# One place of its own for every column part of the gate's result, in an eight-core encoder layer

## The chip, the cores and the metric

The kernel runs on the 8 cores of one Trainium2 chip (cores 0 to 3 on one die, 4 to 7 on the other). The metric is the device time of the slowest core in microseconds (us). Engines are named as in the profile: PE (TensorE matmul), PEld (its weight load), DVE (VectorE), ACT (ScalarE), POOL (GpSimd) and SP (SyncE, which here only issues DMAs).

## The reference, cut to what matters

One encoder layer on 256 tokens of width 4096, in float32: windowed attention with a gated output projection, and then the per-layer embedding, which is the end of the kernel and the part that the change touches.

```python
def per_layer_embed(x, p_i, norm_g, w_gate, w_proj):
    gate = jax.nn.sigmoid((rms_norm(x, norm_g) @ w_gate).astype(jnp.float32))
    return x + (p_i @ w_proj) * gate.astype(x.dtype)
```

## The kernel before

Each core owns 64 tokens and half of the 4096 output columns, so 2048 columns of the result. All weights stream once through the chip's memory into a ring in SBUF (`raw_w`, 11264 columns of float32 for 128 partitions). The stream is cut into 456 units, mostly of 1024 columns (512 KB) or more. Every unit goes through the same four steps, each on one engine and in the order of the units:

- SP issues its load (L323). The load waits until the unit that lay at its place in the ring has been used by DVE (`lo_done`).
- ACT copies it to a rounded high part, `w_hi` (L417), when the load has landed. `w_hi` and `w_lo` are rings of 5120 columns, so a copy also waits for the products of the unit that it overwrites.
- DVE subtracts the high part from the raw weights, which gives the low part `w_lo` (L583).
- PE multiplies high and low part into the sums in PSUM.

Everything else is written by hand into this stream: each engine's program is a loop over the units, and small steps stand behind the unit at which they are due.

The last stage is the gate, x1 @ w_gate, in three passes over the 32 row blocks of w_gate, each with its own columns. The first pass makes 1024 columns (32 units of 1024 columns, four matmuls a unit, L765 and L766), the second 512 (16 units, each of two row blocks, four matmuls), and the third 512 (12 units of two row blocks with six matmuls each, L850 to L852, and then 8 units of one row block, 512 columns, three matmuls). I number the units of the third pass 1 to 20; 1 to 12 are the double ones.

The results are made in five pieces: 0 and 1 (512 columns each, from the first pass), 2 (512 columns, second pass), 3 and 4 (256 columns each, third pass). All go through the tile `gs`, which has two places of 512 columns, used in turn: pieces 0, 2 and 4 in the one, 1 and 3 in the other. In the profile `gs`, like its neighbours `low`, `pj` and `x1`, is part of a large tile with the name `over_aT`. A piece's steps:

- `gate_low` (L512, ACT) copies the half of the sum that lies in the lower partitions to `low`. For pieces 0 and 1 it stands behind unit 2 of the second pass, for piece 2 behind unit 2 of the third.
- `gate_sum` (L712, DVE) adds it to the other half and writes `gs`. It stands one unit later, so for piece 2 behind unit 3 of the third pass. For piece 2 it first waits (L711) until the store of piece 0 has landed (`stored`).
- `gate_sigmoid` (L520, ACT) stands behind unit 5 and works in place.
- POOL multiplies with the projection `pj` (L406) and adds `x1` (L408), in place.
- `store` (L310, SP) sends the piece to `out`. The stores of pieces 0 and 1 stand in SP's program behind the issue of the load of unit 9 of the third pass; those of the pieces 2, 3 and 4 behind the last load. All loads and stores go through the one queue of SP.

Pieces 3 and 4 are the end of the kernel: when all products are done, ACT waits until the place is stored (L575), applies the sigmoid from PSUM (L576), DVE multiplies and adds (L754, L758), and SP stores.

Of the kernel before, what the change touches and what calls it, by code (L numbers as in the profile page):

```python
# [19 lines left out]
ALU = mybir.AluOpType  # L20
ACT = mybir.ActivationFunctionType
# [16 lines left out]
OWN = SEQ * COL_HALVES // CORES  # L38
# [107 lines left out]
def encoder_layer(nc, xT, w_a, w_b, w_out, w_gate, w_proj, pT, g1T, g2T, q_gT, k_gT, sink, key_pos, own_pos, out):  # L146
    ctx = ExitStack()
    with ctx:
# [3 lines left out]
        def sem(name):  # L152
            return ctx.enter_context(nc.semaphore(name))

        def sb_over(name, cols):

            with ExitStack() as under:
                return under.enter_context(nc.sbuf_tensor(name, [P, cols], F32))
# [5 lines left out]
        over = sb_over("over_aT", KT * T_COLS)  # L164
# [6 lines left out]
        x1S = aT[:, :, :].rearrange("q k c -> q (k c)")[:, 0:KT * 2 * OWN].rearrange("q (k s t) -> q k s t", k=KT, s=2)  # L171
        x1, pj = over[0:OWN, 4096:8192], over[0:OWN, 8192:10240]
        low = over[0:OWN, 10240:12288].rearrange("q (b n) -> q b n", b=4)
        gs = over[0:OWN, 12288:13312].rearrange("q (b n) -> q b n", b=2)
        xg = over[:, 13312:14336].rearrange("q (c j t) -> q c j t", c=2, t=OWN)
        x1_junk = over[0:OWN, 14336:16384].rearrange("q (b n) -> q b n", b=4)

# [35 lines left out]
        ss1, ms1, r1 = p_raw[0:OWN, 0, 0:BLOCKS], p_raw[0:OWN, 1, 0:1], p_raw[0:OWN, 1, 8:9]  # L213

        ps = ctx.enter_context(nc.psum_tensor("ps", [P, 8, N], F32))
# [26 lines left out]
        pj_low, pj_ready = sem("pj_low"), sem("pj_ready")  # L242
        g_low, g_sum, g_sig, g_mul, g_out = (sem("g_low"), sem("g_sum"), sem("g_sig"), sem("g_mul"), sem("g_out"))

        stored = [sem("stored_even"), sem("stored_odd")]

        def raw(u):
            return raw_w[:, RAW_AT[u]:RAW_AT[u] + UNITS[u].cols]
# [10 lines left out]
        TOP, BOTTOM = slice(0, OWN), slice(OWN, P)  # L259
# [15 lines left out]
        def gate_part_of(u):  # L275
            for part in range(2):
                i = u - FIRST["gate", part + 1]
                if 0 <= i < 12:
                    return part, i
            return None, None  # L280

        PIECE_NO = {}
# [7 lines left out]
        @block.sync  # L290
        def _(sp):
            def source(unit):
                if unit.kind == "a":
                    return w_a[unit.part, unit.kt]
                if unit.kind == "b":
                    return w_b[unit.part, unit.kt]
                if unit.kind == "out":
                    return w_out[unit.part, unit.kt, unit.sub]
                if unit.kind == "proj":
                    return w_proj[unit.sub, unit.kt]  # L300
                if unit.part == 0:
                    return w_gate[unit.kt]
                block_of = w_gate[KT + (unit.part - 1) * KT // 2 + unit.kt // 2]
                return block_of[:, unit.kt % 2 * N:unit.kt % 2 * N + unit.cols]

            def store(piece):
                n = PIECE_NO[piece]
                _, lo, hi, col = piece
                sp.wait_ge(g_out, n + 1)
                sp.dma_start(out[:, col:col + hi - lo], gs[:, n % 2, 0:hi - lo]).then_inc(stored[n % 2], 16)  # L310

            for u, unit in enumerate(UNITS):
                if unit.kind == "a" and unit.part == 0:
                    kt = unit.kt
                    if kt >= X_RING:

                        sp.wait_ge(x_lo, kt - X_RING + 1)
                        sp.wait_ge(x_squared, kt - X_RING + 1)
                        sp.wait_ge(x_kept, kt - X_RING + 1)
                    sp.dma_start(x_st[:, kt % X_RING, :], xT[kt]).then_inc(x_in[kt % X_RING], 16)  # L320
                if RAW_AFTER[u] > 0:
                    sp.wait_ge(lo_done, RAW_AFTER[u])
                sp.dma_start(raw(u), source(unit)).then_inc(raw_in[u % RAW_SEMS], 16)  # L323
                if u == FIRST["gate", 1] + STORE_AFTER:
                    for piece in PIECES[0]:
                        store(piece)
            for piece in PIECES[1] + PIECES[2]:
                store(piece)
            for half in range(2):
                sp.wait_ge(stored[half], 16 * len(range(half, len(PIECE_NO), 2)))  # L330


        @block.gpsimd
        def _(pool):
# [66 lines left out]
            for piece in PIECES[0] + PIECES[1]:  # L401
                n = PIECE_NO[piece]
                _, lo, hi, col = piece
                part = gs[:, n % 2, 0:hi - lo]
                pool.wait_ge(g_sig, n + 1)
                pool.tensor_tensor(part, part, pj[:, col:col + hi - lo], ALU.mult).then_inc(g_mul, 1)  # L406
                pool.wait_ge(g_mul, n + 1)
                pool.tensor_tensor(part, part, x1[:, col:col + hi - lo], ALU.add).then_inc(g_out, 1)  # L408
# [3 lines left out]
        def _(act):  # L412
# [100 lines left out]

            def gate_sigmoid(piece):
                n = PIECE_NO[piece]
                _, lo, hi_, _ = piece
                act.wait_ge(r1_ready, 1)
                act.wait_ge(g_sum, n + 1)
                part = gs[:, n % 2, 0:hi_ - lo]
                nc.scalar.activation(part, part, ACT.Sigmoid, scale=r1).then_inc(g_sig, 1)  # L520

            act.dma_start(g1[:, :], g1T).then_inc(g1_in, 16)
# [18 lines left out]
            for u, unit in enumerate(UNITS):  # L541
                if unit.kind == "a" and unit.part == 0:
                    token_hi(unit.kt)
                hi(u)
                if u % 2 == 0:
                    small_load(u // 2 - SMALL_AT // 2)
                if u == SMALL_USED:
                    act.wait_ge(vec_in, 64)
                    act.wait_ge(p_in, 16)
                    nc.scalar.activation(pS[:, :, 0, :], p_raw[:, :, :], ACT.Copy).then_inc(p_hi, 1)  # L550
                p, i = phase_of(u)
                if p is not None:
                    attention(p, i, u - i)
                for c, i in x1_parts_of(u):
                    x1_out(c, i)
                b = u - FIRST["proj", 0] - 6
                if 0 <= b < 4:
                    act.wait_ge(unit_done, FIRST["proj", 0] + 2 * PLE_T)
                    act.wait_ge(x1_ready, BLOCKS)
                    nc.scalar.activation(low[:, b, :], ps[BOTTOM, (6, 7, 4, 5)[b], :], ACT.Copy).then_inc(pj_low, 1)  # L560
                part, i = gate_part_of(u)
                if i == 1:
                    for k, piece in enumerate(PIECES[part]):
                        if part == 0 and k == 0:
                            act.wait_ge(pj_ready, 4)
                        gate_low(piece, u - i)
                elif i == 4:
                    for piece in PIECES[part]:
                        gate_sigmoid(piece)
            act.wait_ge(unit_done, len(UNITS))  # L570
            for piece in PIECES[2]:
                n = PIECE_NO[piece]
                bank, lo, hi_, _ = piece

                act.wait_ge(stored[n % 2], 16 * (n // 2))  # L575
                nc.scalar.activation(gs[:, n % 2, 0:hi_ - lo], ps[TOP, bank, lo:hi_], ACT.Sigmoid, scale=r1).then_inc(g_sig, 1)  # L576


        @block.vector
        def _(dve):  # L580
# [124 lines left out]

            def gate_sum(piece):
                n = PIECE_NO[piece]
                bank, lo_, hi_, _ = piece
                dve.wait_ge(g_low, n + 1)
                if n >= 2:  # L710
                    dve.wait_ge(stored[n % 2], 16 * (n // 2))  # L711
                nc.vector.tensor_tensor(gs[:, n % 2, 0:hi_ - lo_], ps[TOP, bank, lo_:hi_], low[:, n % 2, 0:hi_ - lo_], ALU.add)\  # L712
                  .then_inc(g_sum, 1)


# [5 lines left out]
            for u, unit in enumerate(UNITS):  # L721
# [15 lines left out]
                b = u - FIRST["proj", 0] - 7  # L737
# [4 lines left out]
                part, i = gate_part_of(u)  # L742
# [4 lines left out]
            for piece in PIECES[2]:  # L747
                n = PIECE_NO[piece]
                _, lo_, hi_, col = piece
                part = gs[:, n % 2, 0:hi_ - lo_]  # L750
                if n == PIECE_NO[PIECES[2][0]]:
                    dve.wait_ge(g_out, n)
                dve.wait_ge(g_sig, n + 1)
                nc.vector.tensor_tensor(part, part, pj[:, col:col + hi_ - lo_], ALU.mult).then_inc(g_mul, 1)  # L754

                dve.wait_ge(g_out, n)
                dve.wait_ge(g_mul, n + 1)
                nc.vector.tensor_tensor(part, part, x1[:, col:col + hi_ - lo_], ALU.add).then_inc(g_out, 1)  # L758
# [247 lines left out]
```

## Time and profile before

| | |
|---|---|
| median of the runs shown | 874.49 us (two runs, 872.3 and 876.67) |
| the profiled execution | 872.2 us |
| its span, first to last instruction, slowest core (core 5) | 870.3 us |
| spans of the eight cores | 864.3 to 870.3 us |
| granted TensorE clock, mean of the cores | 0.968 to 0.978 |

The span is what the trace covers; the profiled execution took 1.9 us more than that. A row of a timeline gives start and length in us from the start of the span; in brackets stands how long the engine had been idle and what ended that. Instructions of one kind that follow one another closely are one row, with their count behind the x.

### The profile page before, as it was taken

What the parts mean: (1) busy time and instruction counts of PE and PEld (TensorE: products, weight loads), DVE (VectorE), ACT (ScalarE), POOL (GpSimd) and SP (SyncE); (2) the same over time, 40 slices, a digit from 0 to 9 for tenths busy, and PEclk for the clock granted to TensorE, in tenths of its full rate; (3) what the DMA queues carried; (4) which work ended last, traced back from release to release, by engine and by line L of the source; (5) the groups of instructions that cost most, each with busy time, mean ns of one, the idle gap of its engine ahead of it and who ended that gap; (6) DMA issues with size and microseconds to landing.
All of it is one profiled execution on the core that took longest, in us unless ns stands there. A gap on an engine that the chain in (4) does not pass through costs nothing.

```text
span 870.3 us, 8535 instructions; the slowest of 8 cores (864.3 to 870.3 us)
## 1 busy us (share of the span) xinstructions
PE 723.1 (83%) x2886; PEld 503.7 (58%) x2886; DVE 715.2 (82%) x686; ACT 609.9 (70%) x693; POOL 251.4 (29%) x189
## 2 busy tenths in 40 slices
PE   4867888899999889899899898888887688777757
PEld 3545555687676677676666676565564454444424
DVE  5879999888888878888878888888887698878955
ACT  4556666786776866777876877877876686767754
POOL 2545777255041082041092021081300000010412
PEclk9999999899999999999999999999899999999888
DMA  8999999999999999999999999999999999999980
GB/s 259 312 290 329 321 330 325 330 333 332 327 338 331 331 325 330 332 327 336 321 335 330 327 334 331 329 330 325 333 326 325 320 334 320 336 323 330 328 281 26
DMA packets 71868, 276.07 MB, mean 317 GB/s; under 512 B 8784, under 2 KB 13264, under 8 KB 71824
## 3 DMA queue, kind: packets, MB, share of 16 engines
q1 hardware_dynamic: 70672, 275.28, 96.3%
q10 hardware_dynamic: 1152, 0.24, 0.3%
q8 instruction: 23, 0.38, 0.2%
q14 instruction: 21, 0.17, 0.1%
HBM read 274.97 MB, written 0.52 MB: 317 GB/s over the span
## 4 chain that ended last, share of the span: by engine, by line
DMA 60%; DVE 24%; ACT 8%; PE 6%; issue 2%; SPq 0%; ACTq 0%; DVEq 0%
DMA raw_w<-in_w_b 37%; DVE w_lo L583 20%; DMA raw_w<-in_w_out 14%; DMA raw_w<-in_w_gate 7%; ACT w_hi L417 7%; DMA out<-over_aT 2%; PE ps L765 1%; PE ps L766 1%; DVE aT L587 1%; PE ps L850 1%; PE ps L852 1%; PE ps L851 1%; DVE aT L589 1%; DVE zs L617 0%; DVE qs L612 0%
## 5 line engine op out<-in xcount | busy, mean ns | idle before, releaser
L583 DVE TENSOR_TENSOR w_lo<-raw_w,w_hi 128x1024 fp32r<-128x1024 f32 (+1 forms) x456 | 631.1, 1409 | 130.6 <-ACT w_hi L417 128.4
L417 ACT ACTIVATE w_hi<-raw_w 128x1024 fp32r<-128x1024 f32 (+1 forms) x456 | 529.3, 1170 | 235.4 <-DMA raw_w<-in_w_b 124.0
L765 PE MATMUL ps<-w_hi,aT 128*128 128x512 f32 x608 | 255.1, 420 | 51.2 <-DVE w_lo L583 43.4
L766 PE MATMUL ps<-w_lo,aT 128*128 128x512 f32 x608 | 241.6, 397 | 0.0
L765 PEld LDWEIGHTS ps<-w_hi,aT 128*128 128x128 f32 x608 | 115.7, 190 | 124.0 <-DVE w_lo L583 94.4
L765 PE MATMUL ps<-w_hi,goS 128*128 128x512 f32 x256 | 115.4, 451 | 41.6 <-DVE w_lo L583 38.4
L775 PE MATMUL ps<-w_hi,aT 128*128 128x512 f32 x256 | 108.0, 422 | 38.2 <-DVE w_lo L583 34.6
L766 PEld LDWEIGHTS ps<-w_lo,aT 128*128 128x128 f32 x608 | 116.2, 191 | 20.5
L766 PE MATMUL ps<-w_lo,goS 128*128 128x512 f32 x256 | 104.9, 410 | 0.0
L776 PE MATMUL ps<-w_lo,aT 128*128 128x512 f32 x256 | 101.5, 396 | 0.0
L777 PE MATMUL ps<-w_hi,aT 128*128 128x512 f32 x256 | 101.4, 396 | 0.0
L765 PEld LDWEIGHTS ps<-w_hi,goS 128*128 128x128 f32 x256 | 50.3, 197 | 87.7 <-DVE w_lo L583 76.4
L775 PEld LDWEIGHTS ps<-w_hi,aT 128*128 128x128 f32 x256 | 48.8, 191 | 70.8 <-issue 45.5
L777 PEld LDWEIGHTS ps<-w_hi,aT 128*128 128x128 f32 x256 | 48.9, 191 | 11.1
L766 PEld LDWEIGHTS ps<-w_lo,goS 128*128 128x128 f32 x256 | 50.9, 199 | 7.5
L776 PEld LDWEIGHTS ps<-w_lo,aT 128*128 128x128 f32 x256 | 49.0, 192 | 7.8
L387 POOL TENSOR_TENSOR zs<-zs,qs 128x512 f32<-128x512 f32 x4 | 5.2, 1292 | 141.7 <-ACT qs L477 141.7
L364 POOL TENSOR_TENSOR rstd<-ss,mhalf 128x8 f32<-128x8 f32 x4 | 8.9, 2224 | 117.8 <-DVE ss L635 117.8
L352 POOL TENSOR_TENSOR over_P<-over_P 128x256 f32<-128x256 f32 x31 | 41.5, 1338 | 2.4
L398 POOL TENSOR_TENSOR p_raw<-p_raw,mhalf 64x1 f32<-64x1 f32 x1 | 3.8, 3760 | 119.4 <-DVE p_raw L704 119.4
L349 POOL TENSOR_TENSOR over_P<-S 128x256 f32<-128x256 f32 x31 | 33.5, 1080 | 0.0
L345 POOL COPY xo<-S 128x64 f32<-128x64 f32 x32 | 15.2, 475 | 60.3 <-DMA S<-in_xT 60.3
(123 smaller groups left out, 511.1 us busy)
## 6 DMA issues: line engine op xcount, KB each, us to landing
raw_w<-in_w_b SPq DMA_DIRECT2D x128, 768.0 KB, 12.5
raw_w<-in_w_a SPq DMA_DIRECT2D x128, 512.0 KB, 12.8
raw_w<-in_w_out SPq DMA_DIRECT2D x128, 512.0 KB, 14.9
raw_w<-in_w_gate SPq DMA_DIRECT2D x60, 512.0 KB, 15.2
S<-in_xT SPq DMA_DIRECT2D x32, 128.0 KB, 13.4
raw_w<-in_w_proj SPq DMA_DIRECT2D x4, 512.0 KB, 14.6
raw_w<-in_w_gate SPq DMA_DIRECT2D x8, 256.0 KB, 9.7
out<-over_aT SPq DMA_DIRECT2D x3, 128.0 KB, 15.2
```

The lines of the kernel that those rows point to most:

```text
L345: pool.tensor_copy(xo[:, kt, :], x_in_slot[:, 0:OWN]).then_inc(x_kept, 1)
L349: pool.tensor_tensor(x_sq[:, kt % 2, :], x_in_slot, x_in_slot, ALU.mult).then_inc(x_squared, 1)
L352: pool.tensor_tensor(sq_sum, sq_sum, x_sq[:, kt % 2, :], ALU.add).then_inc(own_squares, 1)
L364: pool.tensor_tensor(rstd[:, :], ss[:, :], mhalf[:, :], ALU.pow).then_inc(rstd_ready, 1)
L417: nc.scalar.activation(split(w_hi, u), raw(u), ACT.Copy).then_inc(hi_done, 1)
L583: nc.vector.tensor_tensor(split(w_lo, u), raw(u), split(w_hi, u).bitcast(F32), ALU.subtract).then_inc(lo_done, 1)
L587: nc.vector.scalar_tensor_tensor(aT_rest[:, kt, :], x_st[:, kt % X_RING, :], g1[:, kt:kt + 1], aT_top[:, kt, :].bitcast(F32), ALU.mult, AL ...
L765: nc.tensor.matmul(ps[:, bank, :], stationary, split(w_hi, u, col, N), start=first, stop=False)
L766: return nc.tensor.matmul(ps[:, bank, :], stationary, split(w_lo, u, col, N), start=False, stop=last)
L775: nc.tensor.matmul(ps[:, t, :], top, whi, start=kt == 0, stop=False)
L776: nc.tensor.matmul(ps[:, t, :], top, wlo, start=False, stop=False)
L777: nc.tensor.matmul(ps[:, t, :], rest, whi, start=False, stop=kt == KT - 1)
```

## The change

`gs` becomes one row of 2048 columns, in a part of the large tile that is free by then (the columns from 16384 on, instead of 12288), and each piece is written, worked on and stored at its own columns. So no piece overwrites another one. The two waits for stores go, DVE's in `gate_sum` and ACT's before the last sigmoids; the two semaphores `stored` become one, for which only the end of SP's program waits. No instruction other than these waits is added, removed or moved.

```diff
-        gs = over[0:OWN, 12288:13312].rearrange("q (b n) -> q b n", b=2)
+        gs = over[0:OWN, 16384:18432]
...
-                sp.dma_start(out[:, col:col + hi - lo], gs[:, n % 2, 0:hi - lo]).then_inc(stored[n % 2], 16)
+                sp.dma_start(out[:, col:col + hi - lo], gs[:, col:col + hi - lo]).then_inc(stored, 16)
...
-            for half in range(2):
-                sp.wait_ge(stored[half], 16 * len(range(half, len(PIECE_NO), 2)))
+            sp.wait_ge(stored, 16 * len(PIECE_NO))
...
-                part = gs[:, n % 2, 0:hi - lo]
+                part = gs[:, col:col + hi - lo]
...
-                act.wait_ge(stored[n % 2], 16 * (n // 2))
-                nc.scalar.activation(gs[:, n % 2, 0:hi_ - lo], ps[TOP, bank, lo:hi_], ACT.Sigmoid, scale=r1).then_inc(g_sig, 1)
+                bank, lo, hi_, col = piece
+                nc.scalar.activation(gs[:, col:col + hi_ - lo], ps[TOP, bank, lo:hi_], ACT.Sigmoid, scale=r1).then_inc(g_sig, 1)
...
                 dve.wait_ge(g_low, n + 1)
-                if n >= 2:
-                    dve.wait_ge(stored[n % 2], 16 * (n // 2))
-                nc.vector.tensor_tensor(gs[:, n % 2, 0:hi_ - lo_], ps[TOP, bank, lo_:hi_], low[:, n % 2, 0:hi_ - lo_], ALU.add)\
+                nc.vector.tensor_tensor(gs[:, col:col + hi_ - lo_], ps[TOP, bank, lo_:hi_], low[:, n % 2, 0:hi_ - lo_], ALU.add)\
                   .then_inc(g_sum, 1)
```

## Rows read from the trace of the kernel before

**Rows 1.** Spans and mean granted clock of the cores
```profile
core 4: 864.3 us, clock 0.978
core 5: 870.3 us, clock 0.973
```

**Rows 2.** The page, the chain that ended last, by line
```profile
DMA raw_w<-in_w_b 37%; DVE w_lo L583 20%; DMA raw_w<-in_w_out 14%; DMA raw_w<-in_w_gate 7%; ACT w_hi L417 7%; DMA out<-over_aT 2%; PE ps L765 1%; PE ps L766 1%; DVE aT L587 1%; PE ps L850 1%; PE ps L852 1%; PE ps L851 1%; DVE aT L589 1%; DVE zs L617 0%; DVE qs L612 0%
```

**Rows 3.** The same chain in order of time, the end: start, us, what
```profile
827.17 15.62 DMA out<-over_aT
...
842.88 0.68 DVE over_aT L712
...
844.75 0.69 PE ps L850
...
865.59 0.48 ACT over_aT L576
```

**Rows 4.** What engines waited for from 830 to 866: total, times, longest
```profile
PE ps L850 <- DVE w_lo L583: 9.2, 2, 8.9
DVE over_aT L712 <- DMA out<-over_aT: 8.7, 1, 8.7
```

**Rows 5.** Busy time by stretch: PE, PEld, DVE, ACT, POOL, PE's granted clock, DMA share, GB/s
```profile
750.00:790.00 40.00, 30.05 (x108) 17.40 (x108) 32.60 (x32) 28.84 (x33) 3.76 (x1) 1.00 1.00 328
811.00:816.40 5.40, 3.54 (x12) 2.02 (x12) 5.38 (x4) 4.11 (x5) 5.32 (x3) 1.00 0.99 344
816.40:823.00 6.60, 6.00 (x12) 3.81 (x13) 6.60 (x5) 4.37 (x5) 3.53 (x2) 0.50 0.99 322
...
844.70:850.50 5.80, 5.75 (x14) 3.11 (x15) 5.67 (x5) 3.86 (x5) 5.80 (x1) 0.50 0.58 199
850.50:865.60 15.10, 15.05 (x66) 8.53 (x64) 9.13 (x11) 7.55 (x12) 3.17 (x2) 1.00 0.05 12
```

**Rows 6.** DVE's and ACT's timeline around the wait, 830 to 845
```profile
832.92 1.23 DVE L583 TENSOR_TENSOR w_lo<-raw_w,w_hi 128x1024 fp32r<-128x1024 f32 x1 [0.60 <-ACT w_hi L417]
...
830.97 0.58 ACT L512 ACTIVATE over_aT<-ps 64x512 f32<-64x512 f32 x1
...
833.52 1.06 ACT L417 ACTIVATE w_hi<-raw_w 128x1024 fp32r<-128x1024 f32 x1 [0.63 <-DMA raw_w<-in_w_gate]
835.78 1.06 ACT L417 ACTIVATE w_hi<-raw_w 128x1024 fp32r<-128x1024 f32 x1 [1.20 <-DMA raw_w<-in_w_gate]
843.65 0.72 ACT L520 ACTIVATE over_aT<-over_aT,p_raw 64x512 f32<-64x512 f32 x1 [6.81 <-DVE over_aT L712]
```

**Rows 7.** Landing of loads (L323): third pass's units 6 and 7, and unit 20
```profile
L323 SPq DMA_DIRECT2D raw_w<-in_w_gate x2: 328/328/328, 823.4 to 824.5; - x2
...
DMA to landing us min/median/max: 14.6/14.9/15.1
...
L323 SPq DMA_DIRECT2D raw_w<-in_w_gate x1: 428/428/428, 846.2 to 846.2; - x1
...
DMA to landing us min/median/max: 5.8/5.8/5.8
```

**Rows 8.** DVE's subtract and POOL's timeline, 811 to 854
```profile
814.35 2.30 DVE L583 TENSOR_TENSOR w_lo<-raw_w,w_hi 128x1024 fp32r<-128x1024 f32 x1
...
813.42 2.15 POOL L408 TENSOR_TENSOR over_aT<-over_aT 64x512 f32<-64x512 f32 x1
...
844.45 7.07 POOL L406 TENSOR_TENSOR over_aT<-over_aT 64x512 f32<-64x512 f32 x1 [24.45 <-ACT over_aT L520]
851.60 2.15 POOL L408 TENSOR_TENSOR over_aT<-over_aT 64x512 f32<-64x512 f32 x1
```

**Rows 9.** PE's timeline, the last matmul of the third pass
```profile
865.15 0.40 PE L852 MATMUL ps<-w_hi,aT 128*64 128x512 f32 x1
```

**Rows 10.** Issues of the stores on SP (L310) and their landing
```profile
L310 SPq DMA_DIRECT2D out<-over_aT x5: 466/473/662, 827.2 to 868.0; - x5
...
DMA to landing us min/median/max: 1.9/2.2/15.6
```

More of the change, by code:

```diff
@@ L243, in encoder_layer @@
         g_low, g_sum, g_sig, g_mul, g_out = (sem("g_low"), sem("g_sum"), sem("g_sig"), sem("g_mul"), sem("g_out"))
-        stored = [sem("stored_even"), sem("stored_odd")]
+        stored = sem("stored")
         def raw(u):
@@ L515, in gate_sigmoid @@
                 n = PIECE_NO[piece]
-                _, lo, hi_, _ = piece
+                _, lo, hi_, col = piece
                 act.wait_ge(r1_ready, 1)
                 act.wait_ge(g_sum, n + 1)
-                part = gs[:, n % 2, 0:hi_ - lo]
+                part = gs[:, col:col + hi_ - lo]
                 nc.scalar.activation(part, part, ACT.Sigmoid, scale=r1).then_inc(g_sig, 1)
@@ L572, in _ @@
                 n = PIECE_NO[piece]
-                bank, lo, hi_, _ = piece
-                act.wait_ge(stored[n % 2], 16 * (n // 2))
-                nc.scalar.activation(gs[:, n % 2, 0:hi_ - lo], ps[TOP, bank, lo:hi_], ACT.Sigmoid, scale=r1).then_inc(g_sig, 1)
+                bank, lo, hi_, col = piece
+                nc.scalar.activation(gs[:, col:col + hi_ - lo], ps[TOP, bank, lo:hi_], ACT.Sigmoid, scale=r1).then_inc(g_sig, 1)
         @block.vector
@@ L707, in gate_sum @@
                 n = PIECE_NO[piece]
-                bank, lo_, hi_, _ = piece
+                bank, lo_, hi_, col = piece
                 dve.wait_ge(g_low, n + 1)
-                if n >= 2:
-                    dve.wait_ge(stored[n % 2], 16 * (n // 2))
-                nc.vector.tensor_tensor(gs[:, n % 2, 0:hi_ - lo_], ps[TOP, bank, lo_:hi_], low[:, n % 2, 0:hi_ - lo_], ALU.add)\
+                nc.vector.tensor_tensor(gs[:, col:col + hi_ - lo_], ps[TOP, bank, lo_:hi_], low[:, n % 2, 0:hi_ - lo_], ALU.add)\
                   .then_inc(g_sum, 1)
@@ L749, in _ @@
                 _, lo_, hi_, col = piece
-                part = gs[:, n % 2, 0:hi_ - lo_]
+                part = gs[:, col:col + hi_ - lo_]
                 if n == PIECE_NO[PIECES[2][0]]:
```

## The prediction

> **What bounds the kernel now.** I read the spans of the cores first: core 5 is the slowest, core 4 ends 6.0 us earlier [rows 1]. Then the chain that ended last: over the whole span it is loads of weights with DVE's subtracts between them; the store `out<-over_aT` has only 2% of it [rows 2]. So the change can pay only in that 2% and in what follows from it. Third, the end of this chain in order of time. It enters the store of piece 0 at 827.17 and stays in it for 15.62 us; DVE's sum of piece 2 follows at 842.88, PE's products from 844.75, and then PE alone carries the chain until ACT's sigmoid at 865.59 [rows 3]. Fourth, the waits: DVE stood 8.7 us for this store, and PE 8.9 us in one piece for DVE [rows 4]. The store was that late because it lay in SP's one queue behind some ten loads; a store with nothing ahead of it lands in 1.9 to 2.2 us [rows 10]. Fifth, the stretches: after the stop PE works without a gap, first at a granted clock of 0.50, the lower of its two levels (1.2 GHz; 844.70 to 850.50, 14 matmuls), then at 1.00 (2.4 GHz; 850.50 to 865.60, 66 matmuls in 15.10 us, or 0.229 us each), while DMA has almost nothing left to do (share 0.05) [rows 5].
>
> **What goes.** DVE finished the subtract of unit 3 at 834.15 (832.92 + 1.23) [rows 6] and could have added piece 2 then: ACT's copy to `low` was done at 831.55 (830.97 + 0.58) [rows 6], PE's sum before it. Without the wait the sum runs at 834.15 to 834.83 (0.68 as in [rows 3]). The saving is not the 8.7 us by itself, and not that plus the time at half clock: I follow each stream from 834.15 to see what is late next.
>
> **Loads.** The loads of the units up to 16 don't feel the stop; that of unit 17 is the first that waits for unit 4's subtract, by its place in the ring. Unit 4's high part was ready at 834.58 and unit 5's at 836.84 (starts 833.52 and 835.78, 1.06 each) [rows 6]; these loads were under way before the stop. Unit 6 was issued at 823.4 and landed 14.6 us later, at 838.0; unit 7 at 824.5 and 15.1 later, at 839.6 [rows 7]. Units 17 to 20 were issued after the stop, the last at 846.2, landing 5.8 us later at 852.0 [rows 7]. They will be issued some 6 us sooner. I give them nothing for it: they stand behind the same loads in the same queue, so I leave 852.0 as the last landing. From there: copy at half of 1.06 plus its fixed part, some 0.65, subtract as much, three matmuls of 0.229 and the last one's length, 0.40 [rows 9]: 854.3. This is a floor under the end of the products, not the forecast.
>
> **DVE, ACT and POOL.** Unit 4's subtract runs 834.83 to 836.0, unit 5's 836.9 to 838.1. ACT's sigmoid of piece 2 stands behind unit 5's copy, so 836.84 plus 0.72 [rows 6] is 837.6, and POOL's two operations of the piece start there instead of at 844.45 [rows 8]. Now they lie beside DVE's subtracts in a stretch that counts. How this ends the trace shows both ways: with POOL's L408 beside it a subtract took 2.30 us, not 1.23, so 1.1 more, and POOL's L406 at 844.45 took 7.07 us while DVE ran one subtract after the other [rows 8]. I take the first, 1.1 us for each of the two operations. The first of them falls mostly into DVE's own pause before unit 6 (838.1 to 839.1, when its copy is done), the second between the subtracts of units 6 and 7. So unit 6 is ready at about 840.4, and unit 7, whose copy ends at 840.7, at 842.7 instead of 841.9. From both sides: nothing, if all hides in pauses, or 2 x 1.1.
>
> By the Trainium skill (SBUF — State Buffer, Who interferes with whom), VectorE with two SBUF inputs and GpSimd exclude one another for a whole instruction, and the later one blocks fully. By that rule each of POOL's operations would hold DVE for its full 2.2 us, unit 7 would be ready at 844.9 and the products would end 2.2 us later than below. The trace agrees that one blocks the other, but shows 1.1 us for each, so the sum stays with the row.
>
> **PE.** Units 4, 5 and 6 take 6 x 0.229 = 1.37 us each from when they are ready, and are done by 841.9. From unit 7 on there are 6 double units and 8 single ones, 36 + 24 = 60 matmuls, 13.7 us. DVE needs 1.23 us for a later unit [rows 6], less than 1.37, and had fallen behind its loads by then, so PE becomes the last stream: 842.75 + 13.7 + 0.2 = 856.6. That is 2.3 us behind the floor of the loads, so a moderate delay of loads costs nothing. Without POOL's delay it would be 855.8.
>
> **The end.** From PE's last matmul (start 865.15, length 0.40 [rows 9]) to the end of the span it is 870.3 - 865.55 = 4.75 us, and it does not change: ACT's wait before L576 was fulfilled long before: POOL was through with piece 2 at 853.75 (851.60 + 2.15) [rows 8] and its store takes 2.2 us (the median of [rows 10]). DVE's last products need POOL's piece 2, done by about 843 (by 850 if POOL is held off as at 844.45). SP's program only has one wait fewer at its end, some tenths at most. Nothing before 834 changes: pieces 0 and 1 never waited.
>
> **The sum.** 865.55 - 856.6 = 9.0 us off core 5. Another core than core 5 may then come last, so I count 8.8: 872.2 of the profiled execution becomes 863.4. The median of the two runs shown is 874.49, as one of them took 876.67; the lower agrees with the profiled one. I expect the same spread around the new value and take 864.5.
>
> **Rivals.**
>
> *All of the stop comes back* (chance 0.10). If the last loads do land earlier and POOL's work hides, PE could run almost without a gap from 834.2, with 26 row blocks or 78 matmuls: 17.9 us, to 852.1. Gain 13.4, time 858.8. Against it: units 6 and 7 land at 838.0 and 839.6 whatever DVE does [rows 7]. It is the bound of what this change can give.
>
> *Part of the stretch stays at half clock* (0.14). PE's clock was granted at 0.50 from 816.4 to 823.0, after a stretch (811 to 816.4) in which PE got 12 matmuls, with DVE slowed by POOL; and in the stop's wake [rows 5]. The same pair, DVE and POOL, now meets at 838 to 842, while PE gets 18 matmuls in 6.7 us. For: the likeness of the situation. Against: from 750 to 790 PE got 108 matmuls in 40 us, 2.7 a microsecond as here, at 1.00 throughout [rows 5]. Price: a stretch of 6.6 us at 0.50 costs half of it, 3.3; gain 5.5, time 867.
>
> *The last loads are late* (0.09). All cores now pull without the pause that they had together. If the last load lands at 856 instead of 852, the products end at 858.3: gain 7, time 865. It must be late by over 2.3 us to cost anything, which is how much I allow for in the range.
>
> *Slower: the half clock does not let go* (0.03). Place: PE from unit 6 (840.45) to the end, 66 matmuls. At 14 in 5.80 us [rows 5] they take 27.3 us, to 867.8, 2.3 behind today: time 874.5. It decides at about 18 us of half clock, where the gain of 9 is used up. Against: the two stretches at 0.50 shown ended at 823.0 and at 850.5, each while PE was working nearly without a pause [rows 5].
>
> The Trainium skill (TensorE: Matmul & The Clock Gate, HAM oscillation) tells of a kernel that went back to the low clock at every step, because each step's matmuls were shorter than the wait for its next load. By that rule this end, fed by loads, would be the slower case. The stretch from 750 to 790, where PE was fed by loads too, speaks against it, and the one after 811 for it.
>
> *The change doesn't do what it says* (0.03). Another wait stands right behind the one removed, for `low`, whose copy would have to be late; the trace has it ended at 831.55 [rows 6], so I see no way but one unseen: time unchanged, 872 to 874.
>
> **How the numbers follow.** The forecast, a gain of 7 to 11 us, gets the rest, 0.61, and 864.5. The range reaches from the bound of the gain (858.8) to the half-clock rival at the upper run of today's spread: 859.0 to 870.5. About what a measurement of this kernel can tell from no change is 2%, or 17.5 us; the bound of the gain is 13.4. So faster by over 2% needs help from the spread of the runs: 0.04. Slower by over 2% would take more than the slower rival: 0.02. Within 2%: 0.94.
>
> **What would show it.** Right: no idle time of DVE before L712 of piece 2, which starts at 834 to 835; the store of piece 0 still 15 us under way, with nobody waiting; L406 of piece 2 near 838; a subtract or two of over 2 us there; PE from about 843 without a gap to 856 or 857 at 1.00; the last load landing near 852; the tail of 4.75 us unchanged. Wrong: ACT or DVE waiting for loads in the last 10 us (then loads bound it and the end is at the floor or behind it), a granted clock of 0.50 after 836, or DVE's subtracts all at 2.3 us.

## The result and the profile after

The changed kernel takes 864.59 us (median of 11 runs, 863.66 to 866.18), the kernel before 874.06 (10 runs, 870.5 to 876.67). The ratio is 0.9897, 95% interval 0.9883 to 0.9912: 9.5 us less, and within 2%. The forecast was 864.5.

The profiled execution took 864.7 us. Spans of three cores, the two of [rows 1] and core 7, which is now the slowest:

```profile
core 4: 854.0 us, clock 0.980
core 5: 859.7 us, clock 0.983
...
core 7: 862.9 us, clock 0.978
```

What engines waited for on core 7 from 828 to 863 (total us, times, longest), the counterpart of [rows 4]:

```profile
ACT w_hi L416 <- DMA raw_w<-in_w_gate: 7.1, 12, 1.4
...
PE ps L845 <- DVE w_lo L580: 2.0, 5, 0.6
```

DVE's wait for a store is gone, and PE's 8.9 us with it. What is left on the way to PE is small waits of ACT for loads, and of PE for DVE. DVE's and POOL's timeline on core 7, to be read against [rows 6] and [rows 8]:

```profile
834.47 1.23 DVE L580 TENSOR_TENSOR w_lo<-raw_w,w_hi 128x1024 fp32r<-128x1024 f32 x1 [0.68 <-ACT w_hi L416]
835.61 0.68 DVE L707 TENSOR_TENSOR over_aT<-ps,over_aT 64x512 f32<-64x512 f32 x1
836.29 1.23 DVE L580 TENSOR_TENSOR w_lo<-raw_w,w_hi 128x1024 fp32r<-128x1024 f32 x1
...
839.56 5.40 DVE L580 TENSOR_TENSOR w_lo<-raw_w,w_hi 128x1024 fp32r<-128x1024 f32 x3 [0.34 <-ACT w_hi L416]
...
838.66 1.72 POOL L405 TENSOR_TENSOR over_aT<-over_aT 64x512 f32<-64x512 f32 x1 [16.86 <-ACT over_aT L519]
840.45 2.15 POOL L407 TENSOR_TENSOR over_aT<-over_aT 64x512 f32<-64x512 f32 x1
```

The sum of piece 2 (L707) follows the subtract of unit 3 at once. POOL's two operations now lie beside the subtracts of units 6 and 7, which take 1.90 and 2.31 us; with that of unit 8 these make 5.40 us instead of some 3.6. The stretches (columns as in [rows 5]) on core 7:

```profile
840.00:843.00 3.00, 2.37 (x10) 1.00 (x8) 3.00 (x2) 1.41 (x2) 2.53 (x2) 1.00 0.97 313
843.00:850.00 7.00, 6.27 (x27) 3.44 (x27) 6.12 (x6) 5.52 (x7) 0.00 (x0) 1.00 0.77 292
850.00:858.30 8.30, 8.11 (x36) 4.46 (x34) 5.51 (x9) 4.25 (x8) 0.00 (x0) 1.00 0.03 12
```

The granted clock stays at 1.00 (2.4 GHz), and PE works nearly without a gap from 843.74 to 858.11. Its last pause, of 0.3 us, lies ahead of unit 10, at 848.22.

As a measure that does not depend on when a core reaches the last pass, I take two distances from each core's timelines: from the end of unit 3's subtract to PE's last matmul, and from the landing of unit 12's load, the last of two row blocks, to PE's last matmul. The first is 30.95 us before and 22.32 after, as means over the cores: 8.6 us less. The tail behind PE is 4.8 us in both.

### The profile page after: what moved, and what is told of

Its sections match the earlier page's. It is cut to its first block, busy times and chain, and to the rows that moved or that the text cites. A ratio compares the mean times of both kernels' runs of the same rounds, so it can differ in the third digit from the quotient of the medians.

```text
span 862.9 us, 8532 instructions; the slowest of 8 cores (854.0 to 862.9 us)
## 1 busy us (share of the span) xinstructions
PE 724.6 (84%) x2886; PEld 503.5 (58%) x2886; DVE 714.5 (83%) x686; ACT 609.3 (71%) x693; POOL 240.6 (28%) x189
## 4 chain that ended last, share of the span: by engine, by line
DMA 62%; DVE 16%; ACT 10%; PE 8%; issue 3%; SPq 1%; ACTq 0%; DVEq 0%
DMA raw_w<-in_w_b 41%; DVE w_lo L580 14%; DMA raw_w<-in_w_out 13%; DMA raw_w<-in_w_gate 9%; ACT w_hi L416 8%; PE ps L760 3%; PE ps L761 2%; DVE qs L609 1%; PE ps L770 0%; DVE zs L614 0%; PE ps L772 0%; PE ps L771 0%; SPq L323 0%; PE ps L845 0%; PE ps L846 0%
## 5 line engine op out<-in xcount | busy, mean ns | idle before, releaser
L351 POOL TENSOR_TENSOR over_P<-over_P 128x256 f32<-128x256 f32 x31 | 48.2, 1554 | 2.4
L397 POOL TENSOR_TENSOR p_raw<-p_raw,mhalf 64x1 f32<-64x1 f32 x1 | 1.5, 1491 | 117.2 <-DVE p_raw L701 117.2
L344 POOL COPY xo<-S 128x64 f32<-128x64 f32 x32 | 17.5, 546 | 59.7 <-DMA S<-in_xT 59.6
L394 POOL TENSOR_TENSOR goS<-kvs,goS 128x512 fp32r<-128x512 f32 x4 | 8.8, 2206 | 77.7 <-ACT goS L483 77.7
```

Source lines behind the costliest of these rows:

```text
L344: pool.tensor_copy(xo[:, kt, :], x_in_slot[:, 0:OWN]).then_inc(x_kept, 1)
L351: pool.tensor_tensor(sq_sum, sq_sum, x_sq[:, kt % 2, :], ALU.add).then_inc(own_squares, 1)
L394: pool.tensor_tensor(goS[:, p * HEADS:(p + 1) * HEADS, 1, :], go.rearrange("q (h t) -> q h t", t=OWN), goS[:, p * HEADS:(p + 1) * HEADS, 0 ...
```

## The experiments

The chips of the runs differ (the kernel before had medians of 859.9, 863.8, 873.5 and 864.5 on them), so I read times as ratios to the kernel before on the same chip; expectations in us refer to its 874. The theory at this point was the prediction's: the wait and what follows from it were the 9 us, and now PE's run from unit 7 on is last, started late by POOL, with a slack of 2.3 us for the loads.

| kernel | ratio, 95% interval | unit 3 to PE's end, us | unit 12's landing to PE's end, us |
|---|---|---|---|
| after | 0.9897, 0.9883 to 0.9912 | 22.32 | 9.63 |
| e1: DVE's wait back | 0.9997, 0.9984 to 1.0009 | 30.90 | 18.12 |
| e6: ACT's wait back | 0.9909, 0.9891 to 0.9927 | 22.40 | 9.59 |
| e2: stores four loads earlier | 0.9915, 0.9895 to 0.9936 | 23.17 | 10.66 |
| e2: stores two loads earlier | 0.9962, 0.9936 to 0.9987 | 27.32 | 14.51 |
| e4: before, PE kept busy | 0.9950, 0.9930 to 0.9969 | 28.35 | 16.41 |
| e3: piece 2 on DVE, units 13 and 14 | 0.9894, 0.9872 to 0.9917 | 22.88 | 9.76 |
| e7: two matmuls for three | 0.9884, 0.9863 to 0.9905 | 20.55 | 7.97 |
| f0: after, again | 0.9896, 0.9880 to 0.9913 | 22.71 | 9.77 |
| f4: piece 2 on DVE, at the end | 0.9899, 0.9883 to 0.9914 | 22.91 | 9.58 |
| f2: stores behind the last load | 0.9879, 0.9865 to 0.9892 | 21.99 | 9.75 |
| f3: f4 and f2 | 0.9886, 0.9866 to 0.9906 | 21.24 | 9.59 |
| g: one load more | 0.9930, 0.9907 to 0.9953 | see below | see below |

Distances are means over the eight cores of the one profiled execution.

**Which wait it was (e1, e6).** e1 is the changed kernel with the old semaphores and

```diff
                 dve.wait_ge(g_low, n + 1)
+                if n >= 2:
+                    dve.wait_ge(stored[n % 2], 16 * (n // 2))
```

> The changed kernel, each piece at its own place, but DVE again waits in gate_sum for the store of the piece two numbers before (with the two old semaphores); ACT's wait stays away. Theory (the 9 us are DVE's wait and what follows from it): DVE idles some 8 to 9 us before the sum of piece 2, PE as long, the granted clock falls to 0.50 behind that, and the time is that of the kernel before, 872 to 876. Rival (the place of gs in the tile, or ACT's wait, made the difference): 863 to 867.

The whole gain is gone (0.9997, with an interval of 0.13% to either side). The waits from 815 to 852 on the slowest core, and the stretch of the low clock:

```profile
PE ps L848 <- DVE w_lo L581: 9.2, 1, 9.2
DVE over_aT L710 <- DMA out<-over_aT: 9.0, 1, 9.0
```
```profile
826.40:836.70 10.30, 6.04 (x15) 3.20 (x16) 7.49 (x7) 5.19 (x6) 6.34 (x1) 0.50 0.75 253
```

So the other place in the tile and the missing wait of ACT are worth nothing that this run can tell from zero, and DVE's wait is worth all. e6 has ACT's wait back instead, ahead of the last sigmoids:

```diff
+                act.wait_ge(stored[n % 2], 16 * (n // 2))
                 nc.scalar.activation(gs[:, col:col + hi_ - lo], ps[TOP, bank, lo:hi_], ACT.Sigmoid, scale=r1).then_inc(g_sig, 1)
```

> The changed kernel, but ACT again waits for stores ahead of the last sigmoids, with the two old semaphores. Theory: this wait was fulfilled long before in the kernel before and is so still, since the store of piece 2 is issued 10 us ahead of the end; time 863.5 to 866, as the changed kernel. Rival (ACT's wait had a part in the gain): over 868. A side question: with the semaphores apart, does the store of piece 0 land after some 15 us as in the kernel before, or after some 8 us as the trace of the changed kernel, with one semaphore for all stores, seems to say? I expect 12 to 15, the 8 being the count of two stores on one semaphore.

It stays with the changed kernel (0.9909, and 22.40 us to 22.32). The side question is taken up at the end.

**How the length of the wait counts (e2).** The kernel before, with one number changed, so that the stores are issued four or two loads earlier:

```diff
-STORE_AFTER = 24
+STORE_AFTER = 20
```

> The kernel before, with its waits, but the stores of pieces 0 and 1 are issued four loads earlier. They then stand in the queue behind the load of unit 5 of the third pass, which landed at 835.8 in the kernel before, so the store of piece 0 lands near 836 and DVE waits 1.5 to 2.5 us. Theory (PE is last from unit 7 on, with the two pieces of POOL's work setting when that begins): PE has 78 matmuls of 0.23 from unit 4 on, 17.9 us, and ends near 854.2 plus the wait; up to some 2.4 us of wait is free, so the time is that of the changed kernel, 863 to 867. Rival (every microsecond that DVE waits comes out at the end): 866 to 869.

> The kernel before, with the stores issued two loads earlier, behind the load of unit 7, which landed at 839.6: the store lands near 840 and DVE waits 5.5 to 6.5 us. Theory: end of PE at 854.2 plus the wait, so 3 to 4 us behind the changed kernel, and up to 2 us more if the clock falls to 0.50 behind the stop: 867 to 871, between the two kernels. Rival (the wait is a step: either all of the 9 us or nothing): 864 or 874.

On the slowest cores DVE waited 2.3 and 5.7 us. The first costs 0.9 us from unit 3 to PE's end (23.17 to 22.32), and 0.6 us on the six cores where the granted clock stayed at 1.00 (22.88); on cores 3 and 7 it was at 0.50 for 3.4 us behind the wait. So the wait is neither free nor paid in full, and the interval of the ratio holds the ends of both expectations: this run does not tell the two apart. The second costs 5.0 us, of which a part is the clock, at 0.50 for 6.8 us on the slowest core:

```profile
828.00:834.80 6.80, 4.62 (x11) 2.52 (x12) 6.49 (x7) 4.62 (x5) 4.91 (x1) 0.50 0.99 308
```

The wait is not a step: the time lies between the two kernels, as expected.

**What the clock had cost (e4).** The kernel before, with work for PE while it stands still:

```diff
+                if u == FIRST["gate", 2] + 3:
+                    pe.wait_ge(pj_ready, 4)
+                    for k in range(38):
+                        nc.tensor.matmul(ps[TOP, 7, :], x1S[:, 0, 0, :], x1S[:, 0:4].rearrange("q k s t -> q (k s t)"),
+                                         start=k == 0, stop=k == 37)
                 products(u, unit)
```

> The kernel before, with all its waits, but PE does 38 matmuls on old data into a PSUM bank that is no longer used while it stands still ahead of unit 4 of the third pass; they are extra work and change no result. Theory: the stop is as long as before, the granted clock stays at 1.00 behind it, PE has 78 matmuls of 0.23, and ends 2.5 to 3 us sooner: 871 to 872. So of the 9.4 us that the change brought some 2.8 are the clock's and the rest the wait's. Rival (the half clock behind the stop was hidden by something else): 873.5 to 875.

The clock stays at 1.00 behind the stop (stretches of the slowest core, during the stop and behind it):

```profile
822.00:832.00 10.00, 10.00 (x44) 5.86 (x45) 2.35 (x2) 3.42 (x4) 0.00 (x0) 1.00 0.99 329
833.00:845.00 12.00, 12.00 (x54) 6.99 (x53) 12.00 (x14) 10.25 (x13) 11.08 (x1) 1.00 0.39 125
```

PE ends 2.6 us sooner (30.95 to 28.35), as expected; the times say 0.5%, 4.3 us, with an interval that begins at 2.7. But the 2.6 us are not the clock's alone. DVE's wait was also shorter in this execution (7.7 us to 8.7, means over the cores), and the 38 matmuls end 0.3 to 1.2 us behind unit 4's subtract, so PE is busy without a gap and its own work, 6 + 38 + 78 matmuls of 0.229, makes the 28.3 to 28.4 us on every core. The trace of before gives the clock's part: from the end of DVE's sum to PE's end it has 21.6 us as a mean over the cores, and unit 4's subtract (1.2) with 78 matmuls at 0.229 (17.9) and the last one's extra 0.2 would be 19.3. So I estimate some 2.3 of the 8.6 us for the clock, and 6.3 for the wait itself. The change takes both away.

**What is last now (e3, e7, f4).** e3 is the changed kernel with POOL's part of piece 2 given to DVE:

```diff
-            for piece in PIECES[0] + PIECES[1]:
+            for piece in PIECES[0]:
...
+                if u - FIRST["gate", 2] in (12, 13):
+                    middle(PIECES[1][0], u - FIRST["gate", 2] == 12)
```

`middle` is the product, and one unit later the addition.

> The changed kernel, but the product and the addition of piece 2 are taken from POOL and done by DVE, behind units 13 and 14 of the third pass. Theory (the two operations of POOL beside DVE's subtracts of units 6 and 7 cost some 1.1 us each, and PE is last from unit 7 on): no subtract over 1.3 us after 830, PE is without a gap from some 1 to 2 us earlier, DVE has room for two operations of 0.6 us later; 0.8 to 2 us faster than the changed kernel, 862.5 to 864, and the spans of all cores shorter by that. Rival (loads set the end, POOL's work hides in the pauses): as the changed kernel within 0.4 us, 864.2 to 865.

The subtracts of units 6 and 7 are at 1.22 and 1.23 us again, and yet PE's end is not sooner: 22.88 us. Part of that is DVE, whose two operations now stand ahead of the last subtracts; PE ends 1.4 us behind the last of them, where it ended 2.35 behind in the changed kernel. So e3 speaks against the theory, but not cleanly. e7 takes PE's work away (it leaves out x1's low part times the weights' high part):

```diff
-                            nc.tensor.matmul(where, x1S[:, k, 0, :], wlo, start=False, stop=False)
-                            last = nc.tensor.matmul(where, x1S[:, k, 1, :], whi, start=False, stop=k == KT - 1)
+                            last = nc.tensor.matmul(where, x1S[:, k, 0, :], wlo, start=False, stop=k == KT - 1)
```

> The changed kernel, without the third matmul of each row block in the third pass (low part of x1 times high part of the weights is left out there), so PE has a third less to do in that pass. Theory (PE is the last stream at the end, and DVE and the loads stand 2 to 3 us behind it): PE ends 0.5 us behind DVE's last subtract, 1.5 to 2.5 us sooner than in the changed kernel: 862 to 863.2. Rival (loads or DVE are the bound already): the same as the changed kernel, 864 to 865. Rival (PE alone): 60 matmuls become 40, 4.6 us sooner: 860.

PE ends 0.75 us behind DVE's last subtract, and 1.8 us sooner (20.55 to 22.32), as the trace should have it if PE is last by some 2 us over DVE; the ratio's interval is too wide to say the same. It does not say what starts PE's last run.

Looking for what PE follows, I found the distance from unit 12's landing: in the changed kernel it lies between 9.51 and 9.76 us on all eight cores, while that from unit 3 runs from 21.2 to 23.3. Landing and end on core 7, then on core 5:

```profile
L323 SPq DMA_DIRECT2D raw_w<-in_w_gate x1: 328/328/328, 832.0 to 832.0; - x1
...
DMA to landing us min/median/max: 16.4/16.4/16.4
...
857.72 0.40 PE L847 MATMUL ps<-w_hi,aT 128*64 128x512 f32 x1
...
L323 SPq DMA_DIRECT2D raw_w<-in_w_gate x1: 328/328/328, 830.5 to 830.5; - x1
...
DMA to landing us min/median/max: 14.7/14.7/14.7
...
854.54 0.40 PE L847 MATMUL ps<-w_hi,aT 128*64 128x512 f32 x1
```

Landed at 848.4, PE at its end at 858.1; landed at 845.2, at its end at 854.9. The distance can be worked out: copy 1.06, subtract 1.23, and 30 matmuls (6 of unit 12 and 24 of the 8 single units) of 0.229, the last one longer by 0.17, make 9.3, and the steps between engines the rest. The new theory: the load of unit 12 binds. The single units behind it land every 0.6 to 0.7 us, no later than PE, at 0.69 a unit, can use them.

The theory is right in kind but too narrow. Units 10 and 11 have 42 and 36 matmuls behind them, and from their landing PE's end is never sooner than 12.3 and 10.9 us in the runs with all three matmuls, as it is never sooner than 9.5 from unit 12's. On core 7 it is unit 10's load that the chain that ended last enters:

```profile
830.43 15.39 DMA raw_w<-in_w_gate
845.85 1.07 ACT w_hi L416
846.94 1.24 DVE w_lo L580
...
848.22 0.45 PE ps L845
```

On each of the eight cores PE ends within 0.1 us of the soonest that one of these three loads allows: unit 10's on cores 0, 2, 5 and 7, unit 11's on 1 and 3, unit 12's on 4 and 6. On cores 5 and 6 PE runs unbroken from units 7 and 8 on, so there the prediction's chain is the last one, by less than 0.1 us. With the loads as they landed, POOL's part could not have cost more than that on any core.

f4 tests the theory, with the two operations of piece 2 on DVE behind its last subtract, where it was idle:

```diff
-            for piece in PIECES[0] + PIECES[1]:
+            for piece in PIECES[0]:
...
+            for piece in PIECES[1]:
...
+                nc.vector.tensor_tensor(part, part, pj[:, col:col + hi_ - lo_], ALU.mult).then_inc(g_mul, 1)
...
+                nc.vector.tensor_tensor(part, part, x1[:, col:col + hi_ - lo_], ALU.add).then_inc(g_out, 1)
```

> The changed kernel, with the product and the addition of piece 2 taken from POOL and done by DVE behind its last subtract, where it stood idle for some 3 us. New theory (the load of unit 12, the last double one, binds: copy, subtract and 30 matmuls behind it take 9.5 us): the subtracts of units 6 and 7 go back to 1.23 us, PE gets gaps instead, and the time stays within 0.3 us of the changed kernel; landing of unit 12 to PE's end 9.4 to 9.6 us. Rival (the theory of the prediction: POOL's operations beside units 6 and 7 set where PE's unbroken run begins): 1 to 2 us faster, landing of unit 12 to PE's end under 9 us.

> The changed kernel, unaltered, on the chip of the three kernels beside it, as their measure. 0.988 to 0.991 of the kernel before; from the landing of unit 12's load to PE's last matmul 9.5 to 9.8 us on every core.

f4 is at 0.9899, the changed kernel on the same chip at 0.9896. The subtracts of units 6 and 7 in f4, and PE's products of the same units behind them:

```profile
841.65 1.22 DVE L580 TENSOR_TENSOR w_lo<-raw_w,w_hi 128x1024 fp32r<-128x1024 f32 x1 [1.25 <-ACT w_hi L416]
843.56 1.23 DVE L580 TENSOR_TENSOR w_lo<-raw_w,w_hi 128x1024 fp32r<-128x1024 f32 x1 [0.69 <-ACT w_hi L416]
```
```profile
842.93 0.44 PE L856 MATMUL ps<-w_hi,aT 128*64 128x512 f32 x1 [0.88 <-DVE w_lo L580]
...
844.84 0.44 PE L856 MATMUL ps<-w_hi,aT 128*64 128x512 f32 x1 [0.32 <-DVE w_lo L580]
```

DVE is no longer slowed, but waits for ACT, and ACT for loads; PE gets gaps instead of a later start. Unit 12's landing to PE's end is 9.58. The two intervals alone would still allow a gain of 1 us; together with the floor of the loads, POOL's part costs nothing here, and the prediction's theory falls. (The rivals' signs "under 9 us" here and "8.0 to 8.4" in g, below, could not have been seen under any theory, as the work behind unit 12 takes 9.3 us; what tells is PE's end and the time.)

f0, the changed kernel once more, missed its "9.5 to 9.8 us on every core": core 4 has 9.84, and core 6 11.04. On core 6 PE had stood still for 2.0 us ahead of unit 6, and behind that the granted clock was at 0.50 for 3.4 us:

```profile
841.18 0.66 PE L845 MATMUL ps<-w_hi,aT 128*64 128x512 f32 x1 [1.98 <-DVE w_lo L580]
```
```profile
841.30:844.60 3.30, 3.30 (x8) 1.73 (x9) 3.28 (x3) 1.93 (x3) 0.00 (x0) 0.50 1.02 307
```

So the half clock can come in the changed kernel too. PE ended there 1.4 us behind the soonest that the loads allowed; the span of this core, 863.0 us, stayed just below that of core 4, 863.1.

**Moving the loads (f2, f3, g).** f2 is the changed kernel with the stores of pieces 0 and 1 out of the way of the last loads, which is allowed now that nobody waits for them:

```diff
-                if u == FIRST["gate", 1] + STORE_AFTER:
-                    for piece in PIECES[0]:
-                        store(piece)
-            for piece in PIECES[1] + PIECES[2]:
+            for piece in PIECES[0] + PIECES[1] + PIECES[2]:
                 store(piece)
```

> The changed kernel, with the stores of pieces 0 and 1 issued behind the last load instead of ahead of unit 10's; nothing waits for them any more. New theory (loads bind): units 10 to 20 land some 0.5 to 0.8 us sooner, the time that two stores of 128 KB take in the queue, and PE ends as much sooner: 0.3 to 0.8 us faster than the changed kernel, PE's end still 9.5 us behind unit 12's landing. Rival (POOL's part binds at unit 7): no faster, unit 12's landing to PE's end over 9.9.

> Both together: piece 2 by DVE behind its last subtract, and the stores of pieces 0 and 1 behind the last load. New theory: 0.5 to 1 us faster than the changed kernel, landing of unit 12 to PE's end 9.4 to 9.5 us on every core. Rival (POOL's part): 1.5 to 2.5 us faster.

Unit 12 lands 12.24 us behind unit 3's subtract in f2 and 11.65 in f3, instead of 12.94 in the changed kernel (f0), and PE ends 0.7 and 1.5 us sooner (0.6 and 1.3 without f0's core 6). In f2, with the loads sooner, POOL's part does show: on cores 6 and 7 unit 12's landing to PE's end is 10.25 and 10.12 us, at a clock of 1.00; in f3 no core is over 9.7. The times are 863.08 and 864.19 us beside 865.02; the intervals of all three overlap, so a version faster than the changed kernel is not shown. g does the opposite, one load more ahead of the two stores:

```diff
                 if u == FIRST["gate", 1] + STORE_AFTER:
+                    sp.wait_ge(unit_done, FIRST["gate", 0])
+                    sp.dma_start(over[OWN:P, 16384:18432].rearrange("q (k c) -> q k c", k=2),
+                                 w_gate[0:2, OWN:P, :].rearrange("k q c -> q k c")).then_inc(extra, 16)
```

> The changed kernel, with one more load of 512 KB, which nobody uses, into a free part of the large tile, issued just ahead of the stores of pieces 0 and 1 and so ahead of units 10 to 20. New theory (the load of unit 12 binds the end): unit 12 lands 1.3 to 1.6 us later, what one such load takes in the queue, PE ends as much later, still 9.5 to 9.7 us behind it; from DVE's subtract of unit 3 to PE's end 23.6 to 24.2 us as a mean over the cores instead of 22.3 to 22.7; 0.991 to 0.9915 of the kernel before. Theory of the prediction (PE's run from unit 7 on binds, and loads may be 2.3 us late at no cost): 22.3 to 22.7 us, unit 12's landing to PE's end 8.0 to 8.4, 0.9895 of the kernel before.

The ratio is 0.9930, and its interval begins above the 0.9895 that the prediction's theory wanted. It is more than the new theory's 0.991 to 0.9915, which the interval still holds. The profiled execution (867.1 us, the longest of the seven) shows part of why: unit 12 lands 15.04 us behind unit 3's subtract, 2.4 later and not 1.3 to 1.6, and PE stands still for some 2.3 us ahead of unit 10. On cores 0 to 2 the granted clock is at 0.50 for 3.4 us behind that; on core 0:

```profile
840.50:843.90 3.40, 3.40 (x10) 1.81 (x9) 3.17 (x6) 3.31 (x7) 0.00 (x0) 0.50 0.11 38
```

There the landing of unit 12 to PE's end is 11.2 us; on core 3, where the clock stayed at 1.00, it is 9.78, and PE ends 25.55 us behind unit 3's subtract instead of 21.2 to 23.3: with the loads late the end is late. On cores 4 to 7 the mean granted clock was 0.81 to 0.84, and I read nothing of PE from them.

## Why the prediction was right, and which step of it was not

- **The wait, and that it goes.** Right: e1 brings back the 8 to 9 us of DVE, the 9 of PE, and the time. In the changed kernel the sum of piece 2 follows unit 3's subtract at once.
- **ACT's wait and the tail.** Right: no part (e6), and the tail is 4.8 us as before.
- **The clock.** The granted clock stayed at 1.00 behind unit 3's subtract on all eight cores in the run "after", so the half-clock rivals did not come about there. They were not idle fears: in f0, the same kernel, it fell to 0.50 on core 6, and it fell for 6.8 us behind e2's wait of 5.7 us and on three cores in g.
- **POOL beside DVE.** The delay came as foreseen in kind: 0.7 and 1.1 us on the subtracts of units 6 and 7, where the prediction took 1.1 for each of the two operations. The Trainium skill (SBUF — State Buffer, Who interferes with whom) calls the ports that VectorE and GpSimd share an exclusive lock, and tells of a block for a whole instruction with VectorE's two-port mode, which the prediction took over for these subtracts. The trace agrees that one slows the other but not with a hold for the whole instruction: POOL's second operation spans 2.15 us and cost DVE 1.1. But the 0.8 us that this delay put into the sum (856.6 instead of 855.8) were wrong: f4 takes the delay away, and the time does not move.
- **What is last: the step that failed.** "So PE becomes the last stream: 842.75 + 13.7 + 0.2 = 856.6. That is 2.3 us behind the floor of the loads, so a moderate delay of loads costs nothing." The floor was worked out from the last load, unit 20; between unit 7 and unit 20 no landing was read. It belongs to the last double units, 10 to 12: behind unit 12's landing PE still has 30 matmuls, 6.9 us, while the last eight loads take 5.2 (848.35 to 853.51 on core 7). In the trace of before, unit 12's load was issued at 830.8 and landed

```profile
L323 SPq DMA_DIRECT2D raw_w<-in_w_gate x1: 391/391/391, 830.8 to 830.8; - x1
...
DMA to landing us min/median/max: 16.1/16.1/16.1
```

  16.1 us later, at 846.9. With the 9.5 us behind it this gives 856.4, and unit 10's landing at 844.3 with its 12.3 gives 856.6: the slack of 2.3 us was not there, and the floor lies within 0.2 us of the prediction's 856.6. Two chains, from unit 7 through POOL and from the loads of units 10 to 12, end at the same time, and so the number came out by luck: the loads alone would have set it. f4 shows that the end does not move with POOL; g, on core 3, and f2, as far as one execution each can tell, that it moves with the loads.
- **The size.** From unit 3's subtract to PE's end I had 856.6 - 834.15 = 22.45 us on core 5; the mean over the cores is 22.32 (core 5: 21.5). That another core may come last was allowed for, and it did: the cores' spans run from 854.0 to 862.9.

## What to carry to other kernels

A wait that stands in one engine's order for a transfer is worth what comes last without it, not its own length: follow every stream from the point of the wait on. The floor of a stream of loads must be taken at each load, with all the work that is still to be done behind it, and not only at the last one; where late units are small, an earlier and larger one may bind. When a forecast comes out, check whether the chain it named is the one that moves the time: two chains that end together give the same number.

## What the runs showed that I had not expected

- **A shared semaphore hides when a store lands.** In the changed kernel the store of piece 0 seems to land after 8.5 us, and that of piece 1 after 14.8; with separate semaphores (e6) piece 0's took 15.0:

```profile
DMA to landing us min/median/max: 1.9/8.5/14.8
```
```profile
DMA to landing us min/median/max: 1.9/9.1/15.0
```

  The first row is of the changed kernel's five stores, the second of e6's. The time that the trace gives a landing is when the semaphore reached its count, and with one semaphore the first parts of the second store fill up the count of the first. The Trainium skill (DMA: Bandwidth & Descriptors, Why a DMA increments its semaphore by 16 and not by 1) tells of the same for two transfers on one semaphore; these two rows agree with it. Here only the sum of all five is waited for, so it does no harm.
- **POOL can be held off for long.** In e4, with DVE at work without a pause, one product of POOL took 14.09 us; in the changed kernel the same one took 1.72.

```profile
833.92 14.09 POOL L406 TENSOR_TENSOR over_aT<-over_aT 64x512 f32<-64x512 f32 x1 [23.06 <-ACT over_aT L520]
```
